# Row sums ahead of the small gates' products, with fewer additions and the norm's factor in two halves

## The edit

The small gates' products leave the loop over the tiles and come in one run behind it. The row sums move ahead of them. VectorE adds squares four times and not six, leaving four tiles (0, 4, 6 and 7) for the products with ones, two of which stand inside the loop. VectorE squares tiles 3 and 5 in place of 2 and 5. `rstd` is made in two halves, and the first three jobs are emptied ahead of `bd_rows`.

```diff
-        SQUARES_BY_DVE = (2, 5)
-        SQUARE_SUMS = (((0, 1, 2), (2, 3, 3), (0, 2, 3)), ((4, 5, 4), (6, 7, 6), (4, 6, 6)))
+        SQUARES_BY_DVE = (3, 5)
+        SQUARE_SUMS = {3: (0, 1, 2), 4: (2, 3, 3), 5: (0, 2, 3), 6: (4, 5, 4)}
...
             act.wait_ge(sum_ready, 1)
-            A(rstd[:, :], pair_b[:, :], ACT.Ln, bias=eps_col, scale=1.0 / D)
-            act.drain()
-            A(rstd[:, :], rstd[:, :], ACT.Exp, scale=-0.5).then_inc(rstd_made, 1)
+            for c in range(2):
+                A(rstd[:, half_of(c)], pair_b[:, half_of(c)], ACT.Ln, bias=eps_col, scale=1.0 / D)
+                act.drain()
+                A(rstd[:, half_of(c)], rstd[:, half_of(c)], ACT.Exp, scale=-0.5).then_inc(rstd_made, 1)
...
-                if k == KT - 2:
-                    add_squares(0)
-            add_squares(1)
+                if k in SQUARE_SUMS:
+                    a, b, by_act = SQUARE_SUMS[k]
+                    dve.drain()
+                    dve.wait_ge(sq_act, by_act)
+                    TTs(sq[a][:, :], sq[a][:, :], sq[b][:, :], ALU.add).then_inc(sq_added, 1)
...
-            dve.wait_ge(rstd_made, 1)
-            for buf in convin:
-                V.memset(buf[:, 0:PAD], 0.0)
-            for j in range(FIRST_JOBS - 1):
+            for j in range(FIRST_JOBS):
+                if j < 2:
+                    dve.wait_ge(rstd_made, j + 1)
+                if j == 0:
+                    for buf in convin:
+                        V.memset(buf[:, 0:PAD], 0.0)
                 empty(j)
             dve.wait_ge(g8_ready, 1)
             TTs(bd_rows[:, :], one2[0:16, :], rstd[0:16, :], ALU.mult).then_inc(rows_made, 1)
-            empty(FIRST_JOBS - 1)
...
+            def add_sums(k, added, by_act):
+
+                pe.wait_ge(sq_added, added)
+                pe.wait_ge(sq_act, by_act)
+                for half in range(2):
+                    last = mm(pair_b[:, half_of(half)], first_ones[:, :], sq[k][:, half_of(half)], start=(k == 0), stop=(k == KT - 1))
+                if k == KT - 1:
+                    last.then_inc(sum_ready, 1)
+
             for k in range(KT):
...
-                if k == 0:
-                    pe.wait_ge(wg_made, 1)
-                gates(k, 0)
                 pe.wait_ge(h_lo_made, 2 * k + 2)
                 for j in range(FIRST_JOBS):
                     piece(j, k, FIRST_LO)
-                last = gates(k, 1)
+                if k == 5:
+                    add_sums(0, 3, 0)
+                if k == 6:
+                    add_sums(4, 4, 0)
+            add_sums(6, 4, 5)
+            add_sums(7, 4, 6)
+            pe.wait_ge(wg_made, 1)
+            for k in range(KT):
+                for a in range(2):
+                    last = gates(k, a)
             last.then_inc(g8_ready, 1)
-
-            for half in range(2):
-                for n, k in ((3, 0), (6, 4)):
-                    pe.wait_ge(sq_added, n)
-                    last = mm(pair_b[:, half_of(half)], first_ones[:, :], sq[k][:, half_of(half)], start=(k == 0), stop=(k == 4))
-            last.then_inc(sum_ready, 1)
```

More of the change, by code:

```diff
@@ L1017, in _ @@
                 ).then_inc(wg_made, 1)
[L1019 to L1024, removed]
             ahead.to(0)
```

## The computation

```python
h = rmsnorm(x, g_mix[i])             # x * rsqrt(mean(x*x) + eps) * g
proj = h @ w_in[i]
qkv_a = proj[..., :SPLIT_A]
conv_in = proj[..., SPLIT_A:SPLIT_CONV]
z = proj[..., SPLIT_CONV:SPLIT_Z]
beta_raw = proj[..., SPLIT_Z:SPLIT_BETA]          # 4 columns
decay_raw = proj[..., SPLIT_BETA:SPLIT_DECAY]     # 4 columns
gates = proj[..., SPLIT_DECAY:]
```

## Baseline

| | before |
|---|---|
| median of 3 runs | 527.18 us (526.62 to 527.47) |
| profiled execution, span of the slowest core | 523.1 us |
| spans of the 8 cores | 519.0 to 523.1 us |
| TensorE busy | 455.9 us, 87% |
| VectorE busy | 369.0 us, 71% |
| ScalarE busy | 273.5 us, 52% |
| GpSimd busy | 58.0 us, 11% |
| chain that ended last | PE 55%, DVE 22%, ACT 10% |

### One profiled run, no edit

The page is one execution under the profiler, slowest core; times in us unless marked ns, Lnnn a source line. Parts: engine busy times, 40 slices in busy tenths (PEclk is TensorE's granted clock), DMA queues, the critical chain, the costliest instruction groups (busy, mean ns, idle before and its releaser), DMA issues.

```text
span 523.1 us, 7544 instructions; the slowest of 8 cores (519.0 to 523.1 us)
## 1 busy us (share of the span) xinstructions
PE 455.9 (87%) x2844; PEld 401.1 (77%) x2844; DVE 369.0 (71%) x561; ACT 273.5 (52%) x481; POOL 58.0 (11%) x50
## 2 busy tenths in 40 slices
PE   3989899679596989999879769999789899999993
PEld 3969899679596979998779637777567688888882
DVE  3978578856888733376666676556698898878893
ACT  4934377684211135321013654768458867657666
POOL 0000112300000441000000063335000000000000
PEclk9999999979888878999798978999899988888897
DMA  8721143311111110533524656456889999999911
GB/s 244 229 72 50 43 103 59 80 42 41 41 40 42 40 43 2 195 122 99 174 78 160 219 180 216 132 207 249 278 248 304 294 318 343 340 313 341 335 58 40
DMA packets 22980, 83.88 MB, mean 160 GB/s; under 512 B 2560, under 2 KB 2848, under 8 KB 22816
## 3 DMA queue, kind: packets, MB, share of 16 engines
q1 hardware_dynamic: 21312, 76.43, 45.2%
q10 hardware_dynamic: 1056, 4.87, 3.0%
q0 software_dynamic: 576, 2.10, 2.1%
HBM read 82.84 MB, written 0.54 MB: 159 GB/s over the span
## 4 chain that ended last, share of the span: by engine, by line
PE 55%; DVE 22%; ACT 10%; issue 4%; DMA 4%; DVEq 2%; ACTq 1%; POOL 0%; SPq 0%
PE acc L1594 14%; PE acc L1392 10%; PE pair_b L1594 6%; PE acc L1378 5%; DVE kvb L1056 4%; PE one L1429 3%; DVE w L572 3%; PE pair_a L1392 3%; DVE kvb L1053 2%; PE pair_a L1446 2%; PE acc L1386 2%; DMA x_sb<-x_t 2%; ACT L715 2%; DMA gcb<-gc_rows 2%; DVE sq L1024 1%
## 5 line engine op out<-in xcount | busy, mean ns | idle before, releaser
L1392 PE MATMUL acc<-h_new,w 128*128 128x320 f32 x520 | 92.4, 333 | 6.1 <-DVE w L572 6.1
L568 ACT ACTIVATE w<-raw 128x1024 fp32r<-128x1024 f32 x66 | 67.3, 1052 | 51.6 <-PE acc L1392 22.4
L1392 PEld LDWEIGHTS acc<-h_new,w 128*128 128x128 f32 x520 | 84.9, 206 | 6.7 <-DVE w L572 6.5
L572 DVE TENSOR_TENSOR w<-raw,w 128x1024 fp32r<-128x1024 f32 x60 | 73.2, 1244 | 6.4 <-ACT w L568 6.4
L572 DVE TENSOR_TENSOR wl<-raw,wl 128x1024 fp32r<-128x1024 f32 x54 | 63.2, 1220 | 3.3 <-ACT wl L568 3.3
L1594 PE MATMUL acc<-wl,hT 128*128 128x512 f32 x204 | 53.4, 416 | 0.1
L568 ACT ACTIVATE wl<-raw 128x1024 fp32r<-128x1024 f32 x54 | 53.2, 1053 | 0.1
L1594 PEld LDWEIGHTS acc<-wl,hT 128*128 128x128 f32 x204 | 41.2, 204 | 9.5 <-DVE wl L572 0.5
L1392 PE MATMUL pair_a<-h_new,w 128*128 128x320 f32 x232 | 39.0, 321 | 0.0
L715 ACT ACT_TABLE_LOAD x19 | 24.4, 1283 | 25.5 <-DVE kvb L1056 20.5
L1392 PEld LDWEIGHTS pair_a<-h_new,w 128*128 128x128 f32 x232 | 36.2, 197 | 0.0
(11 more groups left out here) (264 smaller groups left out, 836.6 us busy)
## 6 DMA issues: line engine op xcount, KB each, us to landing
raw<-blocks SPq DMA_DIRECT2D x136, 512.0 KB, 7.1
x_sb<-x_t SPq DMA_DIRECT2D x8, 512.0 KB, 11.2
bias<-bias ACTq DMA_DIRECT2D x4, 640.0 KB, 5.0
gcb<-gc_rows POOLq DMA_DIRECT2D x4, 512.0 KB, 8.1
gains<-gains ACTq DMA_DIRECT2D x1, 1536.0 KB, 8.9
x_res<-x_own ACTq DMA_DIRECT2D x1, 512.0 KB, 3.8
out<-out_sb SPq DMA_DIRECT2D x2, 256.0 KB, 2.4
consts<-consts SPq DMA_DIRECT2D x1, 324.0 KB, 15.1
```

The costliest lines, as they stand in the source:

```text
L568: nc.scalar.activation(w_part(n, 0), raw_block(n), ACT.Copy).then_inc(hi_made, 1)
L572: engine.tensor_tensor(w_part(n, 1), raw_block(n), w_part(n, 0).bitcast(f32), ALU.subtract).then_inc(lo_dve if LO_BY_DVE[n] else lo_pool, 1)
L1392: last = mm(bank_of(j)[:, :job.width], w_part(n, a)[:, part * P:(part + 1) * P], h, start=(first and a + b == 0), stop=(end and a == 1))
```

## Measured

New time over old: 1.0153, so slower.

The changed kernel takes 536.47 us (534.03 to 538.96, 4 runs) against 527.33 us (526.62 to 532.38, 4 runs): a ratio of 1.0153, 95% interval 1.0087 to 1.0219. It is slower.

What follows compares the result with a forecast made beforehand. It took TensorE as the bound where the change acts: gates' 8.3 us exposed and four added products put the next job about 9.4 us later; nearly all reaches the end, less one microsecond, giving 535.3 us, range 530.5 to 538.5.

Steps and rivals of the forecast that it cites:

- The gates cost 8.3 us behind the loop: On TensorE, sixteen halves of the small gates' products, 0.52 us each, move behind the row sums, where nothing hides their 8.3 us.
- Four added plain float32 products cost 3.4 to 3.8 us: In TensorE's row sums, four more plain float32 products add 3.4 to 3.8 us; three such took 2.84 us before.
- VectorE's last low part of h near 31.2 us, the sums near 37.0: Four additions ahead of the last h end VectorE's low part near 31.2, not 29.6; sums ready near 37.0, against 36.46.
- The fourth job 9.4 us late, the columns near 50: TensorE's next job, started at 35.90 before, starts about 9.4 us later; TensorE reads bd_rows near 50 against 41.0.
- bd_rows ends near 46.5: VectorE's bd_rows, needed by the decay's chain, ends near 46.5 in place of 40.9, before TensorE reads it.
- Two saved additions, 2.6 us, are on no bound: VectorE's two saved additions, 2.6 us, shorten nothing that bounds the kernel here.
- The halved factor starts VectorE half a microsecond earlier and helps nothing: The factor in halves starts VectorE perhaps half a microsecond earlier, without gain, since VectorE then waits for the gates.
- One microsecond given back later: Nearly all of the slip reaches the kernel's end; one microsecond is taken off for waits that shorten.
- The other way out, that later waits on VectorE absorb the slip: Later waits on VectorE's convolutions absorb the slip, shorter additions show: about 525.5 us; chance of faster 4%.

## Looking back

### Why the prediction was right, and which of its steps missed

The main cause of the 9.1 us (536.47 against 527.33) is the place of the small gates' products. In the loop they filled time in which TensorE would wait for h; behind the loop their 8.3 us stand alone on the path. With only the gates moved, the kernel before took 534.51 us against 527.97 (ratio 1.0113; the changed kernel beside it 534.81, 1.0145), and from the last tile of h to the columns it took 26.6 us against 18.0 before and 27.2 in the changed kernel. With the gates back in the loop and bd_rows (the gates' rows, scaled by VectorE) back in its place, the changed kernel took 530.03 us.

- **The gates cost 8.3 us behind the loop.** So it was: they run from 39.7 to 48.0 us on the profiled core, with nothing beside them.
- **Four added plain float32 products cost 3.4 to 3.8 us.** The size was right: four products take 3.59 us. But most of it overlaps what the gates' move costs anyway. With the gates already behind the loop, the sums and the rest of the change added 0.3 us to the median, 0.003 to the ratio and 0.6 us to the time of the columns; with the gates in the loop and bd_rows in place, the columns came 2.9 us later.
- **VectorE's last low part of h near 31.2 us, the sums near 37.0.** The low part ended at 33.6 on a core whose last tile came 2.4 us later than on the core of before, so 31.2 held. The sums ended at 39.7 on that core, 37.3 without the late tile; on six of eight cores they held so, on cores 0 and 5 they came 1.7 us later still. The prediction's sum has no term for the granted clock, which falls there. The view of stretches shows it, first for core 0 of the changed kernel, then for core 1 (stretch, length, then busy us and count of TensorE, weight loads, VectorE, ScalarE and GpSimd, granted TensorE clock, share of the DMA engines, GB/s):

```profile
20.00:25.00 5.00, 2.59 (x15) 1.91 (x13) 4.83 (x7) 5.00 (x9) 0.00 (x0) 1.00 0.66 226
25.00:30.00 5.00, 3.24 (x9) 1.86 (x10) 4.83 (x6) 3.73 (x4) 0.00 (x0) 0.85 0.00 0
30.00:35.00 5.00, 5.00 (x18) 3.36 (x17) 4.14 (x5) 0.00 (x0) 0.00 (x0) 0.81 0.13 12
```

```profile
20.00:25.00 5.00, 2.40 (x13) 1.71 (x11) 4.85 (x6) 5.00 (x9) 0.00 (x0) 1.00 0.53 176
25.00:30.00 5.00, 3.46 (x13) 2.25 (x14) 4.83 (x6) 3.53 (x4) 0.00 (x0) 1.00 0.00 0
```

  On core 0, behind 5 us with TensorE busy for 2.59, the granted clock sinks to 0.85 and 0.81, and the first two row sums take 3.26 us, against 1.98 on core 1. Core 1 waited as much and kept 1.00, so waits of this length do not settle it. On cores 3, 4 and 6 it fell too, to 0.66 and 0.79 from 25 to 30 us, but on products behind which TensorE waited for VectorE anyway. The fall goes with the gates' place: with the gates in the loop (the kernel before and the two with the gates put back) all 24 cores kept 1.00 in every such stretch from 15 to 40 us; with the gates behind it (moved alone, and both profiles of the changed kernel) 19 of 24 fell below. So the gates' products also kept TensorE's clock up, which the prediction did not count.
- **The fourth job 9.4 us late, the columns near 50.** From the last tile of h on, the columns came 9.1 us later in the mean (27.1 against 18.0), and by the clock of the span at 50.9 against 41.2.
- **bd_rows ends near 46.5.** This missed. It ended at 49.43, or 47.0 without the late tile. I had overlooked that the 4.8 us of taps behind the third emptying now come ahead of it, so it started only at 48.23. The time did not show it, since TensorE reads the rows behind the fourth job, at 52.12. With the gates back in the loop it did show: TensorE waited 5.57 us for bd_rows and the kernel took 538.35 us, against 530.03 with bd_rows back in its place too. So the change holds a second fault of like size, which the first hides.
- **Two saved additions, 2.6 us, are on no bound.** So it was: VectorE's idle time ahead of the first emptying grew from 2.96 to 5.24 us. With gates and bd_rows in place, the fewer additions, four summed tiles and the factor in halves together brought no gain (530.03 against 527.97).
- **The halved factor starts VectorE half a microsecond earlier and helps nothing.** It started 1.5 us behind the sums and not 2.3, so 0.9 us earlier, and then waited for the gates.
- **One microsecond given back later.** Of 10.1 us at the first load of the decay's rows (gcb), in the mean of the cores, 9.1 us reached the median. That it was just one is in part luck: when the changed kernel ran again beside the experiments, 9.8 us at that load became 6.8 us of the median. The other way out, that later waits on VectorE absorb the slip, did not come: 11.1 us at 62.82 were still 10.6 at 364.61, on the profiled cores. The sum itself is loose by 0.3 us: a slip of 9.4 less one from 527.18 gives 535.6 and not 535.3.

### What to carry to other kernels

Products that need no new input are worth most in the loop whose inputs come slowly; taken out, they cost their full time here, even though something urgent got ahead of them. When an engine's list is reordered, look at all that a helper does at each place (here an emptying with 4.8 us of taps behind it). Undo parts one at a time and also in pairs: one part put back alone made this kernel no faster, as a second part of like cost lay behind it.

### What the runs showed of the hardware

A wait can cost more than its length. With the gates back in the loop and bd_rows late, TensorE had 5.57 us without work; behind them its granted clock was 0.50 on all eight cores from 50 to 54 us, on some until 58, and 16 small products took 3.55 us in place of 1.95. The Trainium skill, "TensorE: Matmul & The Clock Gate", section "What's actually happening", says that the throttled clock is the default and that activity releases it; by that rule the trace agrees, with 0.50 after the idle time and 1.00 again from 60 us on, on the slowest core.

The clock also fell in the midst of work. Core 1 of the changed kernel was busy without a gap from 30 us on, and yet:

```profile
51.00:52.00 1.00, 1.00 (x12) 0.98 (x11) 0.00 (x0) 0.00 (x0) 0.00 (x0) 1.00 0.00 0
52.00:53.00 1.00, 1.00 (x6) 1.00 (x5) 0.00 (x0) 0.00 (x0) 0.00 (x0) 0.63 0.00 0
53.00:54.00 1.00, 1.00 (x5) 1.00 (x5) 0.00 (x0) 0.00 (x0) 0.00 (x0) 0.50 0.00 0
54.00:55.00 1.00, 1.00 (x6) 1.00 (x5) 0.00 (x0) 0.00 (x0) 0.00 (x0) 0.50 0.00 0
55.00:56.00 1.00, 1.00 (x7) 1.00 (x6) 0.00 (x0) 0.00 (x0) 0.00 (x0) 0.67 0.00 0
56.00:57.00 1.00, 1.00 (x9) 1.00 (x8) 0.00 (x0) 0.00 (x0) 0.00 (x0) 1.00 0.08 16
```

So 0.63 and 0.67 here are means of a microsecond in which the clock changed. The 48 products behind the columns take 8.84 us on this core and 7.30 on core 3, where the clock stayed at 1.00. Three cores of the kernel before lose it at the same products (8.83 to 8.85 us). By the rule just cited this would not be expected; the measurement decides, and what sets the fall off was not tested.

The clock of TensorE is worth little where the transfers set the pace. These are stretches of the feed-forward part on the profiled cores, first before, then after:

```profile
410.00:490.00 80.00, 78.57 (x315) 64.78 (x314) 65.67 (x69) 55.09 (x70) 0.00 (x0) 0.84 0.99 329
```

```profile
420.00:500.00 80.00, 76.53 (x340) 61.39 (x339) 70.08 (x73) 60.24 (x73) 0.00 (x0) 1.00 0.99 324
```

After, the granted clock is 1.00 and not 0.84, and 24 products take 5.5 us and not 6.3; yet the DMA engines are busy 0.99 of the time in both, at 329 and 324 GB/s. The faster products end in waits for weights, which now stand in the chain of the changed kernel and were not in that of before:

```profile
460.47 5.50 PE acc L1599 x24
...
467.72 1.24 DVE w L571
...
468.97 15.43 DMA raw<-blocks
...
488.66 15.22 DMA raw<-blocks
```

The Trainium skill, "HBM Reference", section "Specifications (TRN2)", gives about 358 GB/s as the share of one core when both cores of a pair read; the 324 to 329 GB/s here lie 8 to 10% below it. Why the clock was 0.83 to 0.89 on the eight cores in the one trace of before, and 0.98 to 1.00 in the traces of the changed kernel and of all four experiments, was not tested.
